# Opening of a decoder layer: where one weight group is staged, which queue writes K and Q out, and when four tiles of x are taken

**Profiler page.** How to read it: one execution, slowest core, us unless ns; L and a number is a source line. 1 busy time by engine, 2 the same in 40 slices (tenths; PEclk the granted TensorE clock), 3 DMA queues, 4 the chain that set the end, 5 groups by cost and what they waited for, 6 DMA issues and landing times.

```text
span 1084.5 us, 17679 instructions; the slowest of 8 cores (1078.7 to 1084.5 us)
## 1 busy us (share of the span) xinstructions
PE 1025.4 (95%) x5362; PEld 494.2 (46%) x5362; DVE 613.9 (57%) x966; ACT 529.8 (49%) x705; POOL 142.4 (13%) x189
## 2 busy tenths in 40 slices
PE   3989999999999999999889999999999999999995
PEld 2444545454544454774334444444444444444442
DVE  2765455434431246677945656565656565656587
ACT  5544356576766768778983432222222222222143
POOL 1111033002300102531421210000000000000022
PEclk9989999999999999999999999999999999999997
DMA  8988254234412215523397933131313131312034
GB/s 269 308 233 242 86 136 123 85 98 113 127 50 55 64 35 128 143 67 116 100 275 183 217 92 113 35 117 40 117 39 117 40 117 39 117 40 78 1 136 175
DMA packets 74986, 126.42 MB, mean 117 GB/s; under 512 B 24048, under 2 KB 41072, under 8 KB 74352
## 3 DMA queue, kind: packets, MB, share of 16 engines
q1 hardware_dynamic: 57712, 121.05, 37.0%
q10 hardware_dynamic: 17184, 4.25, 2.4%
HBM read 103.65 MB, written 17.37 MB: 112 GB/s over the span
## 4 chain that ended last, share of the span: by engine, by line
PE 81%; DMA 5%; ACT 4%; DVE 4%; issue 4%; POOL 1%; ACTq 0%; SPq 0%; DVEq 0%; POOLq 0%
PE ps_JB L749 19%; PE ps_SA L768 19%; PE ps_SA L590 10%; PE ps_JB L651 10%; PE ps_OB L613 7%; PE ps_JB L646 4%; PE ps_SA L732 3%; ACT sb_BIG L867 2%; PE ps_JB L613 2%; DMA sb_BIG<-sb_BIG 2%; PE ps_SA L651 1%; DMA sb_BIG<-x_loc 1%; PE ps_TB L624 1%; DVE sb_BIG L1306 1%; PE ps_SA L646 1%
## 5 line engine op out<-in xcount | busy, mean ns | idle before, releaser
L867 ACT ACTIVATE sb_BIG<-ps_SA 128x1024 bf16<-128x1024 f32 (+1 forms) x288 | 278.3, 998 | 71.2 <-PE ps_SA L590 52.2
L768 PE MATMUL ps_SA<-sb_BIG 128*128 128x512 bf16 x1024 | 229.2, 381 | 3.7 <-DVE sb_BIG L1254 2.1
L749 PE MATMUL ps_JB<-sb_BIG 128*128 128x512 bf16 x1024 | 226.9, 379 | 1.0 <-ACT sb_BIG L912 1.0
L912 ACT ACTIVATE sb_BIG<-ps_JB 128x512 f32<-128x512 f32 x128 | 76.1, 596 | 293.0 <-PE ps_JB L749 289.5
L1306 DVE TENSOR_TENSOR sb_BIG<-ps_SA,sb_BIG 128x1024 f32<-128x1024 f32 x128 | 156.5, 1223 | 54.3 <-PE ps_SA L768 54.0
L590 PE MATMUL ps_SA<-sb_BIG 80*128 80x512 bf16 (+3 forms) x640 | 174.4, 353 | 12.7 <-ACT sb_BIG L867 11.0
L768 PEld LDWEIGHTS ps_SA<-sb_BIG 128*128 128x128 bf16 x1024 | 97.4, 98 | 129.9 <-issue 24.9
L749 PEld LDWEIGHTS ps_JB<-sb_BIG 128*128 128x128 bf16 x1024 | 100.0, 98 | 122.3 <-issue 1.9
L1254 DVE TENSOR_TENSOR sb_BIG<-sb_BIG 128x512 bf16<-128x512 f32 x128 | 88.3, 691 | 115.3 <-ACT sb_BIG L912 115.3
L613 PE MATMUL ps_OB<-sb_BIG 128*128 128x512 bf16 (+3 forms) x512 | 133.0, 350 | 3.5 <-DVE sb_BIG L1206 3.2
L651 PE MATMUL ps_JB<-sb_BIG 128*128 128x512 bf16 x544 | 133.7, 378 | 2.6 <-DVE sb_BIG L1168 2.6
(11 more groups left out here) (134 smaller groups left out, 944.6 us busy)
## 6 DMA issues: line engine op xcount, KB each, us to landing
sb_BIG<-w_m SPq DMA_DIRECT2D x32, 1024.0 KB, 5.9
sb_BIG<-x_loc SPq DMA_DIRECT2D x48, 512.0 KB, 6.1
sb_BIG<-w_in SPq DMA_DIRECT2D x10, 1024.0 KB, 14.2
y<-sb_BIG SPq DMA_DIRECT2D x15, 512.0 KB, 2.7
sb_BIG<-r_scratch SPq DMA_DIRECT2D x16, 256.0 KB, 4.4
sb_BIG<-k_scratch SPq DMA_DIRECT2D x8, 512.0 KB, 5.5
sb_BIG<-wtap SPq DMA_DIRECT2D x8, 512.0 KB, 5.1
sb_BIG<-w_out SPq DMA_DIRECT2D x8, 512.0 KB, 6.3
```

The lines of the kernel that those rows point to most:

```text
L749: ins = pe.matmul(JB[ft % 2][:], lhsT=W1B[fb % 2][:, k, ft * 128:(ft + 1) * 128], rhs=HN[:, k, 512 * tc:512 * (tc + 1)], start=(k == 0), s ...
L768: ins = pe.matmul(SA[ti % 2][:, half * 512:(half + 1) * 512], lhsT=FF[:, ii % 2, ft, 128 * ti:128 * (ti + 1)], rhs=W2B[:, fb % 2, ft, half ...
L867: a_exp.on(act.activation(out=PTb[:, wi % 3, 0:w], in_=SA[wi % 2][:, 0:w], func=AF.Exp, scale=0.125))
L912: a_rl.on(act.activation(out=rl[:, ft % 2, :], in_=JB[ft % 2][:], func=AF.Relu))
```

**Timings so far.**

- Time, median of 3 runs: 1087.35 us (1087.04 to 1088.05)
- Span of the profiled execution, slowest core: 1084.5 us (cores: 1078.7 to 1084.5 us)
- PE busy: 1025.4 us, 95%
- DVE / ACT / POOL busy: 613.9 / 529.8 / 142.4 us
- PE share of the chain that ended last: 81%
- PE busy in 0 to 20 us: 3.25 us

**Reference program.**

```python
xn = rms_norm(h, g_mix_norm[l])
proj = xn @ w_in[l]                      # 1024 x 2560
q, k, v, u = jnp.split(proj, [ATTN_WIDTH, 2 * ATTN_WIDTH, 3 * ATTN_WIDTH], axis=-1)
q = partial_rope(to_heads(q), cos, sin)
k = partial_rope(to_heads(k), cos, sin)
attn = moba_attention(q, k, to_heads(v)) # gate = q . mean(k block), top 3 blocks
conv = conformer_conv(u, ...)            # a * sigmoid(g), causal depthwise conv, layer norm, swish
mixed = jnp.concatenate([attn, conv], axis=-1)
h = h + mixed @ w_out[l]
h = h + jnp.square(jax.nn.relu(rms_norm(h, g_mlp_norm[l]) @ w_mlp_in[l])) @ w_mlp_out[l]
```

**Patch.** K's staging buffers (2 and 3) are used again for the last weight group (a): `WGRP[4]` goes from buffers 4 and 5, which it had to wait for until Q's weights were cast, to 2 and 3, free once K's weights are cast. The four loads of groups g and a then follow each other, ahead of tiles 8 to 11 of x. The first three write-outs of K and Q (`kw` 0 to 2) are issued by ScalarE instead of SyncE. The squares, scalings and transposes of tiles 8 to 11 move from before and around the gate to behind it, between the g and a jobs. The read-back of Q, whose buffer overlaps buffers 2 and 3, waits for the last casts. ScalarE's warm-up instruction uses a memset constant in place of a loaded one.

```diff
--- before.py
+++ after.py
@@ -216,7 +216,7 @@
         stg = [BIG[:, off // 2: off // 2 + 4096].bitcast(F32).rearrange("p (k c) -> p k c", k=4)
                for off in (off_KA, off_KA + 8192, off_QP, off_QP + 8192, 0, 8192, off_UN, off_UN + 8192)]
 
-        WGRP = [(1024, (0, 1)), (512, (2, 3)), (0, (4, 5)), (2048, (6, 7)), (1536, (4, 5))]
+        WGRP = [(1024, (0, 1)), (512, (2, 3)), (0, (4, 5)), (2048, (6, 7)), (1536, (2, 3))]
 
         cv = Carver(off_F, off_X)
         BD = cv.get([128, 2, 16, 2, 128], BF16)
@@ -398,22 +398,24 @@
             ("cw", 1, 0), job_half(0, 0, "V", 2), job_half(1, 0, "V", 2), job_half(0, 0, "V", 3), ("cw", 1, 1), job_half(1, 0, "V", 3),
             ("sc", 4), job_half(0, 0, "K", 0), job_half(1, 0, "K", 0), ("sq", 5), ("ldw", 1, 1), ("sq", 6), ("cs", 0), ("tr", 4),
             job_half(0, 0, "K", 1), ("sq", 7), ("ldx", 5), ("sc", 5), job_half(1, 0, "K", 1), ("sc", 6), job_half(0, 0, "K", 2),
-            ("ldx", 6), job_half(1, 0, "K", 2), ("ldx", 8), job_half(0, 0, "K", 3), ("tr", 5), ("sc", 7), job_half(1, 0, "K", 3),
-            job_half(0, 1, "V", 0), ("ldx", 7), ("cs", 1), ("sq", 8), ("ldx", 9), ("tr", 6), ("ldw", 2, 0), ("tab",),
-            job_half(1, 1, "V", 0), ("sc", 8), ("hv",), job_half(0, 1, "V", 1), job_half(1, 1, "V", 1), ("ldw", 2, 1), ("sq", 9),
-            job_half(0, 1, "V", 2), ("tr", 7), job_half(1, 1, "V", 2), ("sc", 9), job_half(0, 1, "V", 3), job_half(1, 1, "V", 3),
-            ("cw", 2, 0), ("ldw", 3, 0), job_half(0, 1, "K", 0), ("kw", 0), job_half(1, 1, "K", 0), ("ldw", 3, 1), job_half(0, 1, "K", 1),
-            ("ldw", 4, 0), job_half(1, 1, "K", 1), job_half(0, 1, "K", 2), ("ldw", 4, 1), job_half(1, 1, "K", 2), job_half(0, 1, "K", 3),
-            ("ldx", 10), ("cw", 2, 1), ("kw", 1), ("ldx", 11), job_half(1, 1, "K", 3), ("tr", 8), ("cw", 3, 0), job_half(0, 1, "Q", 0),
-            ("kw", 2), ("ka", 0), ("ka", 1), ("cs", 2), job_half(1, 1, "Q", 0), job_half(0, 1, "Q", 1), job_half(1, 1, "Q", 1),
-            job_half(0, 1, "Q", 2), ("km", 0), ("cw", 3, 1), job_half(1, 1, "Q", 2), ("oh",), ("bw", 0), ("qr", 0), job_half(0, 1, "Q", 3),
-            job_half(1, 1, "Q", 3), ("cw", 4, 0), ("tr", 9), ("gate", 0), ("mx", 0, 0), ("sq", 10), ("hw", 0), ("hw", 1), ("br", 0),
-            job_half(0, 1, "g", 0), ("mx", 0, 1), ("cw", 4, 1), job_half(1, 1, "g", 0), ("mx", 0, 2), job_half(0, 1, "a", 0),
-            ("sq", 11), ("mx", 0, 3), ("ldx", 12), ("sel", 0), ("sc", 10), job_half(1, 1, "a", 0), ("hw", 2), ("von", 0),
-            job_half(0, 1, "g", 1), ("ldx", 13), job_half(1, 1, "g", 1), job_half(0, 1, "a", 1), ("bt", 0), ("sc", 11), job_half(1, 1, "a", 1),
-            ("tr", 10), job_half(0, 1, "g", 2), job_half(1, 1, "g", 2), job_half(0, 1, "a", 2),
-            job_half(1, 1, "a", 2), ("tr", 11), job_half(0, 1, "g", 3), job_half(1, 1, "g", 3), job_half(0, 1, "a", 3),
-            job_half(1, 1, "a", 3), ("hw", 3), ("ldx", 14), ("cs", 3), ("ldx", 15), ("ldx", 16),
+            ("ldx", 6), job_half(1, 0, "K", 2), job_half(0, 0, "K", 3), ("tr", 5), ("sc", 7), job_half(1, 0, "K", 3),
+            job_half(0, 1, "V", 0), ("ldx", 7), ("cs", 1), ("tr", 6), ("ldw", 2, 0), ("tab",),
+            job_half(1, 1, "V", 0), ("hv",), job_half(0, 1, "V", 1), job_half(1, 1, "V", 1), ("ldw", 2, 1),
+            job_half(0, 1, "V", 2), ("tr", 7), job_half(1, 1, "V", 2), job_half(0, 1, "V", 3), job_half(1, 1, "V", 3),
+            ("cw", 2, 0), ("ldw", 3, 0), ("ldw", 3, 1), ("ldw", 4, 0), ("ldw", 4, 1), ("ldx", 8), job_half(0, 1, "K", 0), ("kw", 0),
+            job_half(1, 1, "K", 0), ("ldx", 9), job_half(0, 1, "K", 1),
+            job_half(1, 1, "K", 1), job_half(0, 1, "K", 2), job_half(1, 1, "K", 2), job_half(0, 1, "K", 3),
+            ("ldx", 10), ("cw", 2, 1), ("ldx", 11), job_half(1, 1, "K", 3), ("cw", 3, 0), job_half(0, 1, "Q", 0),
+            ("cs", 2), job_half(1, 1, "Q", 0), ("kw", 1), ("ka", 0), ("ka", 1), job_half(0, 1, "Q", 1), job_half(1, 1, "Q", 1),
+            job_half(0, 1, "Q", 2), ("km", 0), ("cw", 3, 1), job_half(1, 1, "Q", 2), ("oh",), job_half(0, 1, "Q", 3),
+            job_half(1, 1, "Q", 3), ("kw", 2), ("gate", 0), ("qr", 0), ("cw", 4, 0), ("mx", 0, 0), ("sq", 8), job_half(0, 1, "g", 0),
+            ("cw", 4, 1), ("mx", 0, 1), ("sq", 9), job_half(1, 1, "g", 0), ("mx", 0, 2), job_half(0, 1, "a", 0),
+            ("mx", 0, 3), ("sel", 0), ("bw", 0), ("br", 0), ("sc", 8), job_half(1, 1, "a", 0), ("hw", 0), ("sq", 10), ("ldx", 12),
+            ("von", 0), job_half(0, 1, "g", 1), ("sc", 9), ("ldx", 13), job_half(1, 1, "g", 1), ("sq", 11),
+            job_half(0, 1, "a", 1), ("bt", 0), job_half(1, 1, "a", 1), ("hw", 1), ("sc", 10), ("tr", 8), job_half(0, 1, "g", 2), ("sc", 11),
+            job_half(1, 1, "g", 2), ("tr", 9), job_half(0, 1, "a", 2), job_half(1, 1, "a", 2), ("hw", 2), ("tr", 10), job_half(0, 1, "g", 3),
+            job_half(1, 1, "g", 3), ("tr", 11), job_half(0, 1, "a", 3), job_half(1, 1, "a", 3), ("hw", 3), ("ldx", 14), ("cs", 3),
+            ("ldx", 15), ("ldx", 16),
         ]))
 
         slots.append((None, [job_half(n, 2, "K", i) for i in range(2) for n in range(2)]))
@@ -517,7 +519,7 @@
                     b = ("J0", "J1", "S0", "S1", "S2", "S3")[n_job % 6] if si < A_SLOTS - 1 else ("J0", "J1")[n_job % 2]
                     n_job += 1
                 elif kind == "tr":
-                    b = ("T", "O")[item[1] % 2] if si < A_SLOTS else "T"
+                    b = ("O", "T")[item[1] % 2] if si < A_SLOTS else "T"
                 elif kind in ("gate", "bt"):
                     b = "T"
                 elif kind == "job":
@@ -567,6 +569,17 @@
                 if KBG[g - 2][1] == "Q":
                     eng.wait_ge(t_gate.h, KBG[g - 2][0] // 2 + 1)
             return g % 2
+
+        def write_kb(eng, g):
+            p, jk = KBG[g]
+            wait_read(eng, ("job", job_no[(p, jk, 3)]))
+            eng.wait_ge(v_rot.h, g + 1)
+            dst, c = (k_s, chunk_of(p)) if jk == "K" else (q_s, p // 2)
+            cols = slice(512 * c, 512 * (c + 1))
+            for t in range(1, 4):
+                d_kb[g % 2].on(eng.dma_start(out=dst[:, 16 * t - 16:16 * t, cols], in_=kb[:, g % 2, t, :]), 16)
+            d_kb[g % 2].on(eng.dma_start(out=dst[:, 48:56, cols], in_=kb[0:64, g % 2, 0, :]), 16)
+            d_kb[g % 2].on(eng.dma_start(out=dst[:, 56:64, cols], in_=kb[64:128, g % 2, 0, :]), 16)
 
         ITEMS = [(fb, tc) for fb in range(8) for tc in range(4)]
 
@@ -801,6 +814,8 @@
                     a_sq.on(act.activation(out=junk, in_=x_buf(j), func=AF.Square, accum_out=st4[:, 0, j % 4:j % 4 + 1]))
                 elif kind == "tr" and evac_engine(item) == "a":
                     evac_xT(act, item)
+                elif kind == "kw" and item[1] < 3:
+                    write_kb(act, item[1])
                 elif kind == "cw":
                     g, hf = item[1:]
                     w0, slots_ = WGRP[g]
@@ -856,8 +871,8 @@
             d_ident.on(act.dma_start(out=ident[:], in_=ident_d), 16)
             d_vecs.on(act.dma_start(out=vecs[:], in_=vecs_d), 16)
 
-            act.wait_ge(d_ident.h, 16)
-            act.activation(out=warm[:], in_=ident[:, 0:1], func=AF.Square)
+            act.wait_ge(p_const.h, 1)
+            act.activation(out=warm[:], in_=ones1[:], func=AF.Square)
             for si, (wi, items) in enumerate(slots):
                 if wi is not None:
                     act.wait_ge(t_qk.h, wi + 1)
@@ -1421,8 +1436,8 @@
                 elif kind == "ldw":
                     g, hf = item[1:]
                     if g == 4:
-                        sp.wait_ge(a_wc.h, 10 + 2 * hf)
-                        sp.wait_ge(v_wc.h, 10 + 2 * hf)
+                        sp.wait_ge(a_wc.h, 6 + 2 * hf)
+                        sp.wait_ge(v_wc.h, 6 + 2 * hf)
                     load_w(g, hf)
                 elif kind == "tab":
                     d_tab.on(sp.dma_start(out=gbias.rearrange("p a t -> p (a t)"), in_=gb_d), 16)
@@ -1438,24 +1453,15 @@
                     cols = slice(512 * chunk_of(p), 512 * (chunk_of(p) + 1))
                     d_cs[p % 2].on(sp.dma_start(out=cs2[:, p % 2, 0, :], in_=cosT_d[:, cols]), 16)
                     d_cs[p % 2].on(sp.dma_start(out=cs2[:, p % 2, 1, :], in_=sinT_d[:, cols]), 16)
-                elif kind == "kw":
-                    g = item[1]
-                    p, jk = KBG[g]
-                    wait_read(sp, ("job", job_no[(p, jk, 3)]))
-                    sp.wait_ge(v_rot.h, g + 1)
-                    dst, c = (k_s, chunk_of(p)) if jk == "K" else (q_s, p // 2)
-                    cols = slice(512 * c, 512 * (c + 1))
-                    for t in range(1, 4):
-                        d_kb[g % 2].on(sp.dma_start(out=dst[:, 16 * t - 16:16 * t, cols], in_=kb[:, g % 2, t, :]), 16)
-                    d_kb[g % 2].on(sp.dma_start(out=dst[:, 48:56, cols], in_=kb[0:64, g % 2, 0, :]), 16)
```

(7 more changed lines are left out.)

**Estimate beforehand.** Transfers and TensorE together were taken to bound the opening. Gains of 3.5 us (earlier cast), perhaps 1 us (clock) and 0.3 us (start), less 0.5 us for issuing writes, gave about 4.3 us: 1083.0 us, range 1079.0 to 1088.0.

**Outcome.** About level: a run takes 0.47% more time than it did.

Three executions of the changed kernel took 1091.88, 1092.34 and 1093.77 us, those of the kernel before 1087.04 to 1088.05. The ratio is 1.0047, with a 95% interval of 1.0032 to 1.0062: slower, by about 5.1 us. The profiled execution took 1091.88 us; its cores span 1084.5 to 1090.3 us, before 1078.7 to 1084.5.

A forecast was written before the change was run, and what follows sets the result against it.

The forecast's parts named there:

- What bounds the opening: Opening, 40 to 80 us: transfers and TensorE bind together; PE waits 3.7 us for ScalarE's last cast.
- The cast ends near 64.7 instead of 68.2: Last weight cast: 1 MB less of x ahead of the last weights, at 296 GB/s, makes it 3.5 us earlier.
- The cost of issuing: ScalarE's fifteen writes: 3 us for a write-out, mostly inside the wait for x, 0.5 us left on the path.
- The clock: Matmuls after the last cast: 2.5 us lost at the reduced clock, of which perhaps 1 us is gained back.
- The start: Kernel start: 0.3 us gained, as the first weights, not the warm-up, end the wait.
- TensorE bounds what follows, so most of the gain should reach the end.: After the opening: TensorE is the limit, so most of the gain reaches the end, about 4.3 us.
- The named way to the other side: ScalarE's writes cost over 1 us each; Q's evacuations, gate, last casts held 5 us each; 1090 us; chance of slower 0.13.

**Why the prediction was wrong.**

The forecast was 4.3 us faster (1083.0 us, range 1079.0 to 1088.0); the kernel became 0.47% slower, 1.0032 to 1.0062, about 5.1 us. The main cause is that ScalarE now issues three write-outs of K and Q. It reaches the first one 5.2 us later than SyncE did, and the write-out then passes slowly beside the loads. In the changed kernel it kept the buffer in which Q is gathered until 62.4 us on the slowest core, ScalarE stood 10.5 us for it, and the gate began 5.2 us late and attention 6.8 us late in the mean of the cores. With the write-outs put back on SyncE's queue, at their old places, and all else as changed, the gate stood at 59.5 us, attention began 0.8 us late, and the ratio fell from 1.0047 to 1.0020.

That the ratio did not fall to 1 has a second cause, which the first one covers in the changed kernel: the new places of the items around the gate (tiles 8 to 11, the loads, the writes of the convolution input). With only the new staging buffers and the earlier warm-up, so that these too were back, the ratio was 0.9999 (0.9988 to 1.0011). By the ratios alone the two kernels are hardly told apart, since the interval of 1.0020 reaches down to 0.9999. The mean spans of the eight cores do it: 2.9 us over the kernel before with the write-outs put back, 0.3 us under it with the staging and the warm-up alone.

Point by point:

- What bounds the opening. The forecast took transfers and the wait for ScalarE's last cast as the limit. That was right for the kernel before, and PE's wait for that cast did shrink, from 3.66 to 0.42 us. But the forecast priced only the loads and the casts. It did not follow the one thing that a write-out gives back, its source buffer, though the code makes the next Q wait for it. In the kernel before no such wait is seen, since the write-out is gone by then, and it was taken for free: the three write-outs stood in the sum at 0.5 us, and in the changed kernel they held the gate by 5.2 us. This is the step that failed.
- "The cast ends near 64.7 instead of 68.2", for 3.5 us of gain. It ended at 72.3 on the slowest core. The gain of the load order itself is there: with the write-outs put back the last cast ran 2.1 us earlier than before in the mean of the cores, and with Q in its own buffer and its write-out on SyncE 2.9 us. But in neither did attention begin earlier than before, so nothing of it reached the end. In the changed kernel the cast is late because it is ScalarE's list that carries it, behind the 10.46 us wait for the buffer and 3.46 us of issuing. With Q in another buffer ScalarE still cast only at 66.5 and 68.8 us, after 5.29 us of issuing.
- The cost of issuing. The estimate was 3 us for a write-out, with 0.5 us of it on the path. The size was right, 3.2 to 4.3 us for five writes in the changed kernel. The place was wrong: the third write-out stands right before casts whose weights are there, and nothing covers it.
- The clock, expected to give back 1 us. It took more: PE's length at reduced clock from 20 to 200 us, counted as length times (1 - clock), went from 1.7 to 3.8 us in the mean, since the gap before the gate grew to 6.9 us and the matmuls behind it ran slowly (the gate 3.41 us instead of 1.95).
- The start, 0.3 us. The first V matmul came 1.0 us earlier on the slowest core (17.75 against 18.77 us), but the first K matmul did not, 28.4 against 28.2 us in the mean: the weights decide there, as the forecast said, and nothing was left of it.
- "TensorE bounds what follows, so most of the gain should reach the end." It carries a loss as well: 6.8 us at the first attention matmul are 6.2 us at the last up-projection. But lateness also arises behind the opening. With the writes put back, 0.8 us at the first attention matmul had become 4.4 at the first convolution matmul, by VectorE's waits of 4.68 and 3.57 us for writes of the convolution input and a clock of 0.87 and 0.79 after the gap that they left. The forecast had no term for these writes.
- The named way to the other side was write-outs that hold up Q's evacuations, the gate and the casts by 5 us each, at 1090 us. The gate's 5.2 us and the casts' 4.1 fit it, and the time came out 2 us above it; but it put them down to ScalarE's time for issuing. For the gate it was the buffer that the first write-out held, and ScalarE's standing for it; the 3.46 us of issuing the third one came on top, before the casts.

The same queue in the kernel before cost less: with only the write-outs moved the ratio was 1.0007 (0.9996 to 1.0017), ScalarE's wait for the buffer 0.7 to 2.7 us on the eight cores instead of 8.9 to 11.9, and the gate 3.7 us late. The whole cost was seen only with the queue and the new order together. Three things stay open. How the second cause divides between tiles 8 to 11 behind the gate and the writes of the convolution input was not tested. Why attention began no earlier although the casts did is not shown. And with Q in its own buffer and Q's write-out on SyncE, attention was only 0.3 us late and the ratio still 1.0043, which by time alone is that of the changed kernel; so how much of the 0.47% a mended opening gives back is known only roughly.

**What to carry to other kernels.**

A write-out is finished when its source buffer is needed again, not when it is issued. Before moving one to another engine, find who reuses the buffer, and look when that engine's own list reaches the write: here 5 us later than SyncE's did. Give the reader another buffer if the write also has to pass beside a queue full of loads. When an engine's list is reordered around a wait that was removed, look also at the small transfers that moved behind something: a 128 KB write that leaves some microseconds later can stop VectorE, and through it TensorE and its clock.

**What the runs showed of the hardware.**

- Two queues took turns at the 16 DMA engines nearer by packets than by bytes. From 50 to 62 us 588 packets of about 1 KB went beside 1255 of about 2.6 KB. Between 50 and 54 us the loads' packets were of 2.0 KB and went 2.4 to 1, between 56 and 62 us of 3.4 KB and 2.0 to 1, so that the small ones got fewer bytes as the others grew. The half megabyte that SyncE's queue moved in about 6 us, after some 7 us in line, took about 12 on ScalarE's, after some 4.
- Issuing a transfer costs the engine more while transfers are backed up. The five writes of Q took ScalarE 1.93 + 0.63 + 0.61 us in the changed kernel after 65 us, and 3.26 + 1.12 + 0.62 us when they went out at 61.
- Gaps of PE of 1.8 and 6.9 us were followed by matmuls mostly at the lower of the two clock levels, 1.2 instead of 2.4 GHz: eight in 3.39 us against 1.89, the 32 small ones of the gate in 3.41 against 1.95. So a wait can cost more than its own length; not each one does at once, as four matmuls right behind a gap of 2.84 us took their usual 1.02 us; the fifteen behind the next gap, of 1.24 us, took 5.08.
